# Second layer's input projection: another order of ScalarE's exponentials, weight splits and kept parts, and of VectorE's factor and gate products

### What does this kernel compute?

```python
u = modulate(rmsnorm_2(x, norm_mix_g[l]), sh_mix, sc_mix)
p = u @ w_in[l]                                  # 1024 x 2816, 22 tiles of 128 columns
y_conv = conformer_conv(p[..., :2 * CONV_CH], ...)   # first step: a * sigmoid(b)
y_rwkv = rwkv7_mix(p[..., 2 * CONV_CH:], ...)

def rwkv7_mix(p_rwkv, mu, ...):
    xs = p + mu * (prev - p)                     # token_shift
    r, k, v, wl, al, gl = jnp.split(xs, RWKV_SPLITS, axis=-1)
    w = -jax.nn.softplus(-(w0 + jnp.tanh(wl) @ w2)) - 0.5
    decay = jnp.exp(-jnp.exp(w))
    a = jax.nn.sigmoid(a0 + al @ a2)
    kk = k * k_k                                 # then normed per head
    k = k * (1 + (a - 1) * k_a)
    # step: state = state * decay + (state . -kk) (kk * a) + v k;  y = state . r
```

### Which lines change?

ScalarE: the kept parts of tiles 0 and 1 now stand ahead of the weight splits of tiles 3 and 4 that used to precede them. The exponential `e2` comes first; after it come the split of tile 16 and the kept part of tile 13, then the exponential `sw`, the copy of window 3, and last `e1`, with a semaphore step of its own. VectorE: the product `kk * aa` and the low half of tile 16 now stand ahead of the shift of tile 13, and the products with `e2` and `sw` stand ahead of the gate products of tiles 14 and 15 and the shift of tile 16. No instruction's size changes, and the number of operations is the same.

```diff
             def kept_part(n):
                 kind, f = MIX_ORDER[n]
-                split(MIX + n + AHEAD)
+                if n > 1:
+                    split(MIX + n + AHEAD)
...
                 ins_.then_inc(S("mix_taken"), 1)
+                if n <= 1:
+                    split(MIX + n + AHEAD)
...
             act.wait_ge(S("cum"), 4)
-            act.activation(e1[:, :, :], cum[:, :, :], ACT.Exp, scale=-LAMBDA)
             act.activation(e2[:, :, :], cum[:, :, :], ACT.Exp, scale=LAMBDA).then_inc(S("e2"), 1)
+            for n in range(12, 14):
+                kept_part(n)
             act.wait_ge(S("cum"), 5)
             act.activation(sw[:, :, :], sw[:, :, :], ACT.Exp, scale=-LAMBDA).then_inc(S("e2"), 1)
-            act.wait_ge(S("e2"), 1)
+            window_taken(3)
+            act.activation(e1[:, :, :], cum[:, :, :], ACT.Exp, scale=-LAMBDA).then_inc(S("e2"), 1)
+            act.wait_ge(S("e2"), 3)
             act.wait_ge(S("key_made"), 1)
...
-            for n in range(12, 14):
-                kept_part(n)
-            window_taken(3)
             for n in range(14, 17):
                 kept_part(n)
...
-            def shift(n):
+            def shift(n, split_too=True):
...
-                split(MIX + n + AHEAD)
+                if split_too:
+                    split(MIX + n + AHEAD)
...
-            shift(13)
             own.wait()
             own.mark(dve.tensor_tensor(bf[:, :, :], kk[:, :, :], aa[:, :, :], ALU.mult))
-            conv_in(14)
+            split(MIX + 13 + AHEAD)
+            shift(13, False)
             dve.wait_ge(S("e2"), 1)
             own.wait()
             own.mark(dve.tensor_tensor(bf[:, :, :], bf[:, :, :], e2[:, :, :], ALU.mult))
-            conv_in(15)
             own.mark(dve.tensor_tensor(kf[:, :, :], xk, e2[:, :, :], ALU.mult))
             dve.wait_ge(S("e2"), 2)
-            shift(16)
             own.after(dve.scalar_tensor_tensor(zf[:, :, :].rearrange("p a b -> p (a b)"), kk[:, :, :].rearrange("p a b -> p (a b)"), -1.0,
                                                sw[:, :, :].rearrange("p a b -> p (a b)"), ALU.mult, ALU.mult))
             dve.sem_inc(S("mixer_made"), 1)
+            conv_in(14)
+            conv_in(15)
+            shift(16)
             conv_in(17)
...
             dve.wait_ge(S("shifted"), mix_count(len(MIX_ORDER), SHIFTED))
+            dve.wait_ge(S("e2"), 3)
             own.mark(dve.tensor_tensor(rf[:, :, win_cols], r_win[:, :, :], e1[:, :, win_cols], ALU.mult))
```

### Where does the old version spend its time?

The page is one execution under the profiler, slowest core; times in us unless marked ns, Lnnn a source line. Parts: engine busy times, 40 slices in busy tenths (PEclk is TensorE's granted clock), DMA queues, the critical chain, the costliest instruction groups (busy, mean ns, idle before and its releaser), DMA issues.

```text
span 683.1 us, 14161 instructions; the slowest of 8 cores (671.0 to 683.1 us)
## 1 busy us (share of the span) xinstructions
PE 568.5 (83%) x5810; PEld 503.1 (74%) x5810; DVE 430.6 (63%) x801; ACT 310.5 (45%) x614; POOL 103.2 (15%) x143
## 2 busy tenths in 40 slices
PE   6999999999989999999999998996888783243333
PEld 5999899999968999999999976996888632000000
DVE  4554787986637788867888767454642326954453
ACT  5645544475437566656666655562523312200001
POOL 0036800000000000000000001000592004244420
PEclk9899999999999999999999999999999868555555
DMA  8874376766693787876799732653572514999994
GB/s 250 302 247 133 112 259 212 250 213 202 181 325 94 227 268 244 244 244 218 225 269 304 258 124 83 203 187 124 173 240 94 182 63 139 321 345 344 344 345 138
DMA packets 35777, 149.07 MB, mean 218 GB/s; under 512 B 4096, under 2 KB 4608, under 8 KB 30464
## 3 DMA queue, kind: packets, MB, share of 16 engines
q1 hardware_dynamic: 30528, 112.89, 51.7%
q0 software_dynamic: 4608, 33.56, 14.4%
q10 hardware_dynamic: 576, 1.71, 0.9%
HBM read 148.01 MB, written 0.13 MB: 217 GB/s over the span
## 4 chain that ended last, share of the span: by engine, by line
PE 61%; DMA 14%; DVE 10%; issue 5%; POOL 4%; ACT 4%; SPq 0%; ACTq 0%; DVEq 0%; POOLq 0%
PE bank L1731 15%; PE bank L1732 15%; PE bank L1733 15%; DMA arena<-in_uv,arena 10%; DMA raw<-in_w_in 2%; POOL arena L1702 2%; POOL arena L1693 2%; ACT w_hi L645 2%; DMA raw<-in_w_up 2%; DVE w_lo L1042 1%; PE bank L2378 1%; PE bank L2335 1%; PE bank L2038 1%; PE bank L1781 1%; PE bank L2213 1%
## 5 line engine op out<-in xcount | busy, mean ns | idle before, releaser
L1731 PE MATMUL bank<-x_pair,w_hi 128*128 128x256 f32 x800 | 234.2, 293 | 10.1 <-DVE w_lo L1042 5.6
L1732 PE MATMUL bank<-x_pair,w_hi 128*128 128x256 f32 x800 | 228.8, 286 | 0.0
L1733 PE MATMUL bank<-x_pair,w_lo 128*128 128x256 f32 x800 | 228.7, 286 | 0.0
L1042 DVE TENSOR_TENSOR w_lo<-raw,w_hi 128x1024 fp32r<-128x1024 f32 x122 | 151.3, 1240 | 54.4 <-ACT w_hi L645 53.6
L1731 PEld LDWEIGHTS bank<-x_pair,w_hi 128*128 128x128 f32 x800 | 156.0, 195 | 18.5 <-issue 9.3
L1732 PEld LDWEIGHTS bank<-x_pair,w_hi 128*128 128x128 f32 x800 | 156.0, 195 | 0.1
L1733 PEld LDWEIGHTS bank<-x_pair,w_lo 128*128 128x128 f32 x800 | 155.9, 195 | 0.0
L645 ACT ACTIVATE w_hi<-raw 128x1024 fp32r<-128x1024 f32 x122 | 128.3, 1052 | 19.6 <-DMA raw<-in_w_in 11.7
L2378 PE MATMUL bank<-arena 128*32 128x256 f32 x256 | 34.4, 634 | 73.3 <-DVE arena L1598 73.3
L2378 PEld LDWEIGHTS bank<-arena 128*32 128x32 f32 x256 | 6.6, 141 | 100.5 <-DVE arena L1598 100.2
L1590 DVE SCALAR_TENSOR_TENSOR arena<-arena 128x1024 f32<-128x1024 f32 x32 | 39.2, 1226 | 42.4 <-DMA arena<-in_uv,arena 42.3
(11 more groups left out here) (349 smaller groups left out, 824.5 us busy)
## 6 DMA issues: line engine op xcount, KB each, us to landing
raw<-in_w_in SPq DMA_DIRECT2D x54, 512.0 KB, 5.2
arena<-in_ada SPq DMA_DIRECT2D x48, 512.0 KB, 6.0
raw<-in_w_up SPq DMA_DIRECT2D x44, 512.0 KB, 5.9
raw<-in_w_down SPq DMA_DIRECT2D x22, 512.0 KB, 5.0
spare<-in_w_q SPq DMA_DIRECT2D x5, 1024.0 KB, 5.9
raw<-in_w_branch SPq DMA_DIRECT2D x8, 512.0 KB, 5.8
raw<-in_w_out SPq DMA_DIRECT2D x8, 512.0 KB, 4.0
spare<-in_w_out SPq DMA_DIRECT2D x8, 512.0 KB, 4.7
```

The costliest lines, as they stand in the source:

```text
L1042: dve.tensor_tensor(w_lo[:, s], raw[:, s], w_hi[:, s].bitcast(F32), ALU.subtract).then_inc(lo_ready, 1)
L1731: pe.matmul(o, w, xh, start=start, stop=False, skip_group_check=True)
L1732: pe.matmul(o, w, xl, start=False, stop=False, skip_group_check=True)
L1733: return pe.matmul(o, wl, xh, start=False, stop=stop_, skip_group_check=True)
```

### How long did it take before?

| what | value |
|---|---|
| time, median of 3 runs | 688.55 us (686.62 to 700.31) |
| the profiled execution's own time | 684.95 us |
| its span on the slowest core (core 3) | 683.1 us (cores 671.0 to 683.1) |
| mean granted TensorE clock of that core | 0.893 |
| busy share of the span: PE, DVE, ACT, POOL | 83%, 63%, 45%, 15% |
| the chain that ended last, share by engine | PE 61%, DMA 14%, DVE 10%, issue 5%, POOL 4%, ACT 4% |

### What was predicted before the run?

No engine is full; a chain hopping between TensorE, ScalarE, VectorE and weight ring loads sets the time. Terms of 4.5 us, less up to 1 us given back, left about 3.8 us; predicted 684.3 us, range 680.8 to 687.8.

### What happened to the run time?

Run time went down by 1.0%.

The kernel after takes 682.08 us in the median, the kernel before 688.55 us. Both medians take in executions of a slower state, in which cores of one die ran at a lower clock; the ratio compares the other executions alone. It is 0.9899, with a 95% interval of 0.9867 to 0.9931: 1.01% of 688.55 us is 6.9 us less (4.7 to 9.2). The direction and the range of the prediction held; the gain is about twice the 3.8 us that its terms summed to.

The account below looks back on a forecast made before the run.

Parts of the forecast that it names:

- First term: ScalarE, split of tile 3 ahead of the first kept part: swapping them brings TensorE's next tile and its chain forward about 0.95 us.
- Second term: Tile 16's split and low half moved earlier: ScalarE gains about 0.4 us, VectorE another 0.8; TensorE starts tile 16 about 1.2 us earlier.
- Third term: VectorE's factor products no longer wait for window 3's transpose and end before TensorE asks; some 2.3 us of idle go.
- The amount given back at the last tile's load: Last weight tile, loaded when window 4 is done, may be late for its matmuls, giving back up to 1 us.
- The forecast way to a slower kernel: ScalarE waits for tile 16's load ahead of exponential sw; a load 5 us later than estimated gives about 691 us.

### Why the forecast gain was too small

The main cause of the 6.9 us: TensorE waited less at two places, and ran tile 16 of the input projection at full clock. From the first exponential to tile 16's start the eight cores took 6.10 us in the mean instead of 8.20; tile 16 itself took 2.98 instead of 4.39; and from its end to the first turn of a factor it was 2.24 instead of 4.66. That is 5.9 us of a stage that got 5.7 us shorter. The parts alone add up: with tile 16's split early alone the ratio to the kernel before was 0.996 (0.9942 to 0.9977), with the factor products early alone 0.9943 (0.9921 to 0.9964), and the two shortfalls sum to 0.0097, against 0.0101 of the whole change.

**First term, kept parts ahead of the splits: forecast 0.95 us, wrong.** It was the difference of two starts on one core, the slowest of its execution. The forecast had the split of tile 3 hold up the first kept part. On that core the first kept part started 3.90 us after the start of the norm's last block, but on four of the eight it already started at 2.53 or 2.54, with the same split ahead of it and so with nothing to gain: there the split ended about when TensorE's matmuls of tile 0 did, which the kept part waits for too, and TensorE went on to the next tile without a gap. On the other four the split itself began late, behind transfers that ScalarE issues just before it, one of which took longer to issue. That issue on core 3, and the same one on core 0, in the kernel before (start, length, instruction):

```profile
420.04 1.82 ACTq L846 DMA_DIRECT2D arena<-in_keys  x1
420.70 0.46 ACTq L846 DMA_DIRECT2D arena<-in_keys  x1
```

On each of the four late cores the kept part was later than 2.53 us by as much as its longest issue was longer than the usual 0.45 or 0.46 us (0.49, 0.83, 0.92 and 1.37 us, to about 0.01 us). The mean gain at that place was 0.39 us, and none of it reached the first exponential, which came 34.9 us after the stage's start before and 35.3 after. On the way there a core loses about 1.6 us at the lower clock up to two times: five times on the eight cores before and nine after. With this swap alone the ratio was 0.9995 (0.9979 to 1.0012), and that loss came 11 times. The six kernels traced without the swap, one execution of each, had it 5 or 6 times. That points to the swap as what brings the added losses; no run shows how, so it stays open.

**Second term, tile 16's earlier start: forecast 1.2 us, measured 2.1.** The mechanism was right: ScalarE's split moved up until its load ended the wait. The size of the load was wrong. It was taken from another load of the ring, 6.94 us; after the change tile 16's load took 5.17 us on core 3. The trace of the kernel before already held a nearer price: the three loads issued when window 2's buffers came free, tile 16's among them, took 6.2 us in the median on core 3, and 4.7 to 6.3 us over the eight cores. In the mean of the cores the split began 3.3 us after the table load of the first exponential, instead of 5.0 us in the kernel before, where the forecast had 4.6. So ScalarE gave 1.7 us and not 0.4. VectorE gave 0.74 us, near the 0.8 forecast, of which 0.3 went again: the shift of tile 13 now stands behind the low half of tile 16, and TensorE starts only after it.

**A term that was missing: tile 16's clock, 1.4 us.** Before, TensorE was idle for 3.3 to 3.7 us ahead of tile 16 on every core, and the granted clock then averaged 0.61 to 0.68 over its matmuls. The levels are 1.2 and 2.4 GHz; such a mean is a stretch at the lower one. After, the idle time was 1.0 to 2.3 us and the clock 1.00 on every core. That the lower clock came with the idle time, and that no earlier start is needed to be rid of it, was shown by filling the gap in the kernel before with seven matmuls whose result nobody reads: nothing started sooner, tile 16 took 2.96 us in the mean, at 1.00 on every core, and the ratio was 0.9969 (0.9947 to 0.999). The length of the idle time does not settle it alone. With only the kept parts moved, four of eight cores kept 1.00 behind 3.2 to 3.7 us of it; with the whole change but for that move, two of eight ran tile 16 at 0.62 behind 2.0 and 2.7 us. So full clock on all eight cores is in part the luck of the traced execution. The Trainium skill says in TensorE: Matmul & The Clock Gate (Part 1) that "the default state is throttled, and activity releases the throttle"; this trace agrees, with 4.43 us at 0.61 behind an idle gap of 3.29 us and 2.98 us at 1.00 behind one of 1.58 us on the same core.

**Third term, the factor products off the path: forecast 2.3 us, measured 2.4.** VectorE's product zf had been in line behind gate products that waited for TensorE's own transposes. With the products first, TensorE turned the factors directly behind window 4's matmuls. With this part alone the stretch from tile 16's end to that turn fell from 4.66 to 2.14 us, and the way to tile 16 and tile 16 itself kept their 8.20 and 4.39 us.

**The amount given back at the last tile's load: forecast up to 1 us, measured 0.2 us in the mean, and at another place.** From the first turn to the end of the stage it took 9.53 us after and 9.72 before. Before, 9.31 us on six cores, with a low-clock stretch on the other two. After, no core had such a stretch there, and four cores stood idle 0.1 to 0.7 us longer than in the 9.31 us, ahead of the matmuls of window 5 and not of the last one. The profile names nothing that released them; by the code they wait for the loads of their two tiles and for a copy by ScalarE; on the core with the longest wait that copy was over 1.5 us earlier, which leaves the loads. One core also idled 1.05 us ahead of window 4, which counts before the first turn.

In all: 0.95 became nothing, 1.2 became 2.1, 2.3 became 2.4, 1.4 was not in the sum, and of the deduction 0.2 was left. (The sum itself did not match the time named: its terms left a gain of 3.8 us, and 684.3 us is 4.25 us below 688.55.) That the time still fell inside the range is in part luck: the term that came to nothing was made up for by one that the forecast did not have. The forecast way to a slower kernel, a late load that holds up ScalarE's exponential, did not come about: the load did end ScalarE's wait, but early.

### What carries over to other kernels?

Where one engine serves several others in program order, look for the instruction that waits for the consumer's own later work while work the consumer needs stands behind it; here moving three products ahead of such waits was worth 2.4 us. When a reorder shortens an idle gap of TensorE, also price the matmuls behind it at the clock that they may now get, as a chance and not as a sure gain: 24 matmuls took 4.4 us or 3.0 us, and equal gaps before them did not always end alike. And read a term from all cores before it goes into a sum: one that measured 1.4 us on the slowest core was zero on half of them.

### What did the runs show of the hardware that was not expected?

The clock did not fall in the gap: over the 3.29 us without work it is shown as 1.00, and the spacing of the matmuls went from 0.12 to 0.21 us only after tile 16 had begun. Nor does the same gap always do it. With the kept parts ahead of the splits alone, core 3 idled as long and ran tile 16 at full clock, as three other cores did. The view by stretches (length; busy time and count of PE, PEld, DVE, ACT and POOL; granted clock; DMA share; GB/s), the gap and tile 16:

```profile
459.93:463.64 3.71, 0.00 (x1) 0.03 (x1) 1.76 (x3) 2.07 (x6) 0.00 (x0) 1.00 0.71 236
463.64:466.60 2.96, 2.96 (x25) 2.96 (x25) 0.99 (x1) 0.00 (x0) 0.00 (x0) 1.00 0.49 179
```

These four cores had lost 1.6 us at the lower clock twice earlier in the stage and had a later low-clock stretch behind the first factor turn; a fifth core with two such losses ran tile 16 at 0.69. Why the stretches fall where they do on a core is open.
